# Second and third row-table products moved behind the first two gate/up products, overflow table writes spread over six superblocks

**Profile.** The page is one execution under the profiler, slowest core; times in us unless marked ns, Lnnn a source line. Parts: engine busy times, 40 slices in busy tenths (PEclk is TensorE's granted clock), DMA queues, the critical chain, the costliest instruction groups (busy, mean ns, idle before and its releaser), DMA issues.

```text
span 1101.4 us, 10066 instructions
## 1 busy us (share of the span) xinstructions
PE 968.4 (88%) x3432; PEld 507.8 (46%) x3432; DVE 415.5 (38%) x680; ACT 234.7 (21%) x559; POOL 298.4 (27%) x344
## 2 busy tenths in 40 slices
PE   4898999799987999999999999985996999999910
PEld 3464566344543444445657645555443444444300
DVE  5379999964451122100003412235231212112156
ACT  2321033234583011101103401130110111111111
POOL 6452042324463122100003512111143121121037
PEclk9898999799998999999999999985898999999965
DMA  9410301402001200305100060034697999999562
GB/s 331 149 39 0 115 0 36 118 1 77 1 1 39 76 0 17 137 3 189 50 27 1 1 272 33 39 128 189 253 414 302 395 423 421 393 412 401 206 233 114
DMA packets 46230, 166.12 MB, mean 151 GB/s; under 512 B 8514, under 2 KB 13890, under 8 KB 33892
## 3 DMA queue, kind: packets, MB, share of 16 engines
q1 hardware_dynamic: 39460, 152.88, 36.1%
q0 software_dynamic: 6720, 12.60, 3.1%
HBM read 157.92 MB, written 18.03 MB: 160 GB/s over the span
## 4 chain that ended last, share of the span: by engine, by line
PE 61%; POOL 4%; DVE 3%; issue 3%; ACT 2%; DMA 2%; POOLq 0%; SPq 0%; DVEq 0%; ACTq 0%
PE ps L1592 28%; PE ps L1939 8%; PE ps L1968 7%; PE ps L1942 5%; PE ps L1667 2%; PE ps L1916 2%; PE ps L1692 2%; PE ps L1871 1%; PE ps L1751 1%; PE ps L1740 1%; POOL hres L644 1%; PE ps L1601 1%; POOL hT L746 1%; DMA hT<-h_rows,gidx 1%; PE ps L1836 1%
## 5 line engine op out<-in xcount | busy, mean ns | idle before, releaser
L1592 PE MATMUL ps<-hT,ring 128*128 128x512 f32 (+1 forms) x512 | 171.6, 499 | 1.7 <-ACT hT L900 1.0
L1592 PE MATMUL ps<-ring,hT 128*128 128x512 f32 (+1 forms) x384 | 145.6, 540 | 0.9 <-issue 0.9
L1592 PEld LDWEIGHTS ps<-hT,ring 128*128 128x128 f32 x512 | 100.2, 197 | 71.4 <-issue 62.3
L1179 DVE SCALAR_TENSOR_TENSOR cat<-early,cpar,cat 128x798 f32<-128x798 f32 x120 | 131.0, 1092 | 3.9
L1592 PEld LDWEIGHTS ps<-ring,hT 128*128 128x128 f32 x384 | 72.7, 190 | 71.0 <-issue 68.6
L746 POOL TENSOR_SCALAR hT<-hT,rinv 128x512 f32<-128x512 f32 (+1 forms) x48 | 66.2, 1391 | 84.3 <-DVE rinv L1276 84.3
L1592 PE MATMUL ps<-ring,cat 128*128 128x512 f32 x192 | 83.3, 593 | 0.7 <-ACT cat L1003 0.7
L812 POOL DMA_INDIRECT pair_rows<-hT,sidx x22 | 22.0, 1001 | 182.4 <-DVE hT L1516 181.6
L1250 DVE TENSOR_REDUCE nmax<-ps 128x1 f32<-128x256 f32 x24 | 10.2, 425 | 154.9 <-PE ps L1667 154.9
L753 POOL TENSOR_SCALAR memx<-memx,rinv 128x256 f32<-128x256 f32 x24 | 22.1, 924 | 154.3 <-DVE rinv L1234 154.3
L1968 PE MATMUL ps<-ring,memx 128*64 128x512 f32 (+1 forms) x144 | 59.9, 611 | 0.7 <-DVE memx L1506 0.7
(11 more groups left out here) (259 smaller groups left out, 1457.1 us busy)
## 6 DMA issues: line engine op xcount, KB each, us to landing
ring<-w_down SPq DMA_DIRECT2D x16, 1024.0 KB, 16.8
early<-w_gate SPq DMA_DIRECT2D x12, 1024.0 KB, 10.5
early<-w_up SPq DMA_DIRECT2D x12, 1024.0 KB, 14.2
ring<-w_gate SPq DMA_DIRECT2D x10, 1024.0 KB, 13.1
ring<-w_up SPq DMA_DIRECT2D x10, 1024.0 KB, 16.3
scr<-w_down SPq DMA_DIRECT2D x8, 1024.0 KB, 15.6
cat<-w_down SPq DMA_DIRECT2D x8, 1024.0 KB, 15.3
scr<-w_gate SPq DMA_DIRECT2D x5, 1024.0 KB, 10.3
```

The source lines that it names most:

```text
L1179: ins = v.scalar_tensor_tensor(out=acc[:, c, :], in0=src, scalar=cpar[:, c, k:k + 1], in1=acc[:, c, :], op0=ALU.mult, op1=ALU.add)
L1592: last = t.matmul(out_of(bank), lhs(k), rhs(k), start=(k == 0), stop=(k == KC - 1))
```

**Starting point.**

| what | us |
|---|---|
| time, median of 3 runs | 1100.15 (1097.07 to 1100.38) |
| profiled execution, its own time | 1103.19 |
| its span | 1101.4 |
| TensorE busy in the span | 968.4 (88%) |
| VectorE, ScalarE, GpSimd busy | 415.5, 234.7, 298.4 |
| mean DMA rate over the span | 151 GB/s |

**Reference program.**

```python
def _hier_moe(h, w_rg, b_rg, w_re, b_re, w_gate, w_up, w_down):
    ...
    g_prob = jax.nn.softmax(g_logits, axis=-1)
    grp_1h = jax.nn.one_hot(jnp.argmax(g_logits, -1), N_GROUPS, dtype=jnp.float32)
    p_grp = jnp.sum(g_prob * grp_1h, -1, keepdims=True)
    ...
    top_v, top_i = lax.top_k(e_logits, TOP_K)
    top_w = jax.nn.softmax(top_v, axis=-1) * p_grp
    ...
    for e in range(N_EXPERTS):
        he = jax.nn.silu(t @ w_gate[e]) * (t @ w_up[e])
        y = y + comb[:, e:e + 1] * (he @ w_down[e])
```

**Modification.** The second and third `first` products leave the routing part: TensorE does the second behind the gate/up product of superblock 0 and the third behind that of superblock 1. VectorE makes the second masks ahead of the superblock loop, reads the second table and makes the third masks after its work on superblock 0, and reads the third table after that on superblock 1; the copy that signals `scratch_done` stands behind that. GpSimd waits for each table at the superblock that first needs it, and issues two of the twelve table writes in each of superblocks 3 to 8, not all in superblock 2. The late parts of routing move back by one superblock.

```diff
@@ GpSimd
-            pool.wait_ge(tabs_done, 3)
-            pool.wait_ge(order_ready, 1)
             for m in range(NSB):
+                if m == 1:
+                    pool.wait_ge(order_ready, 1)
+                if m in (1, 2):
+                    pool.wait_ge(tabs_done, m + 1)
                 if m + 2 < NSB:
                     gather(m + 2)
                 if m >= 1:
                     scatter(m - 1)
-                if m == 2:
+                if m == 3:
                     pool.wait_ge(table_init, 16)
+                    pool.wait_ge(slots_ready, 2)
+                if 3 <= m < 3 + NT:
                     for k in range(2):
-                        pool.wait_ge(slots_ready, k + 1)
-                        for i in range(NT):
-                            g.indirect_dma_start(table_dram, bass.IndirectOffsetOnAxis(ap=slots[:, k, i:i + 1], axis=0),
...
+                        g.indirect_dma_start(table_dram, bass.IndirectOffsetOnAxis(ap=slots[:, k, m - 3:m - 2], axis=0),
...
@@ VectorE, routing
-            spread(1)
             bank = full(dve, "order")
             v.tensor_copy(ctl[:, 1 + 2 * LIST:1 + 2 * LIST + NE], bank[0:1, 0:NE]).then_inc(order_ready, 1)
             bank = full(dve, "caps")
-            v.tensor_copy(capr, bank[:, 0:NE])
-            tabled(1)
-            spread(2)
-            tabled(2)
-            v.tensor_copy(belowf, tokf).then_inc(scratch_done, 1)
+            v.tensor_copy(capr, bank[:, 0:NE]).then_inc(route_dve, 1)
@@ VectorE, superblocks
             block_dve_T(0, 0)
+            spread(1)
             for m in range(NSB):
                 if m >= 1:
                     block_dve_hT(m - 1, (m - 1) % 2)
                 block_dve(m, m % 2)
+                if m < 2:
+                    tabled(m + 1)
+                    if m == 0:
+                        spread(2)
+                    else:
+                        v.tensor_copy(belowf, tokf).then_inc(scratch_done, 1)
                 if m + 1 < NSB:
                     block_dve_T(m + 1, (m + 1) % 2)
                 if m >= 1:
                     block_dve_out(m - 1, (m - 1) % 2, (m - 1) // 2)
-                if m == 0:
+                if m == 1:
                     late_slots()
-                elif m == 1:
+                elif m == 2:
                     late_weights()
-                elif m == 2:
+                elif m == 3:
                     late_list()
@@ TensorE
-            first(1)
-            first(2)
...
             block_T(0, 0, 0)
+            pe.wait_ge(route_dve, 6)
             for m in range(NSB):
                 block_gu(m)
+                if m < 2:
+                    first(m + 1)
                 if m >= 1:
                     block_hT(m - 1, (m - 1) % 2)
                 if m + 1 < NSB:
                     block_T(m + 1, (m + 1) % 2, (m + 1) // 2)
                 if m >= 1:
                     block_down(m - 1)
-                if m == 1:
+                if m == 2:
                     late_base()
-                elif m == 2:
+                elif m == 3:
                     late_list()
```

More of the change, by code:

```diff
@@ L226, in plan_banks @@
     take("tr", "firstD")
-    for key in ("firstA", "firstB"):
-        take("pv", key)
-    for key in ("base", "list"):
+    for key in ("firstA", "firstB", "base", "list"):
         place[key] = (7, used[7])
@@ L846, in _ @@
                     scatter(m - 1)
-                if m == 2:
+                if m == 3:
                     pool.wait_ge(table_init, 16)
+                    pool.wait_ge(slots_ready, 2)
+                if 3 <= m < 3 + NT:
                     for k in range(2):
-                        pool.wait_ge(slots_ready, k + 1)
-                        for i in range(NT):
-                            g.indirect_dma_start(table_dram, bass.IndirectOffsetOnAxis(ap=slots[:, k, i:i + 1], axis=0),
-                                                 tvals[:, i, k, :], None, bounds_check=T * NE - 1,
-                                                 oob_is_err=False).then_inc(table_done, 16)
+                        g.indirect_dma_start(table_dram, bass.IndirectOffsetOnAxis(ap=slots[:, k, m - 3:m - 2], axis=0),
+                                             tvals[:, m - 3, k, :], None, bounds_check=T * NE - 1,
+                                             oob_is_err=False).then_inc(table_done, 16)
             scatter(NSB - 1)
@@ L1866, in first @@
                 key = ("firstD", "firstA", "firstB")[m]
-                bank = claim(key)
+                if m < 2:
+                    bank = claim(key)
+                else:
+                    pe.wait_ge(tabs_done, 2)
+                    bank = ps[:, place[key][0], :]
                 for k in range(2):
```

**After the run.** The edit cost 0.83% of the run time.

The changed kernel took 1107.84 us (median of 5 runs, 1106.96 to 1108.04) against 1097.07 us before (1095.40 to 1100.38); ratio 1.0083 with a 95% interval of 1.0057 to 1.0108. It is 6 to 12 us slower. The ratios in this document are not quotients of the medians; the quotients (1.0098 here) lie inside the intervals. The profiled execution took 1108.01 us, its span is 1106.3 us.

The account below looks back on a forecast made before the run. Row tables bound the stretch until 773.5 us, then TensorE and weight loads nearly level. The late load gives 796 + 2.5 + 47 + 4 = 849.5 against 845.49, 4 us later to the end: 1104 us, range 1096 to 1111.

Parts of the forecast that it names:

- The main cause: Sixth expert's gate/up load, waiting for the moved scratch copy, leaves near 796 instead of 773.9 us; all later loads queue behind.
- the number: At the sixth superblock's start: 849.5 us against 845.49 before, 4 us later.
- The two times in the forecast: Sixth expert's load: freeing copy near 796 us, plus 2.5; seventh expert's down weights landed 47 us after that.
- the wait that it named: Before the sixth superblock: TensorE waits for the seventh expert's down weights, then a down product of 4 us, starting at 849.5.
- the 0.58 share of 846 to 860: DMA's busy share there absorbs the backlog that is left, so the 4 us shift stays to the end.
- The term for the second half of the expert part: Behind the sixth superblock: no further loss, the shift of 4 us staying to the end.
- The early start: First superblock starts about 766 instead of 773.5 us; with the two products returning between gate/up products, worth about 2 us.
- The spread writes: Sixth superblock's rows: spreading removes the wait for their 8.78 us gather, but buys nothing, since TensorE waits for weights instead.
- The other side: Late load costs no wait: gather's wait, slow clock and earlier start come off, some 12 us, for 1088; chance of faster 0.14.

**Why the prediction was right in direction and half in size.**

The forecast was 1104 us, 4 us above the 1100 of the kernel before; the change came out 9 us slower (ratio 1.0083, median 1107.84).

**The main cause, forecast and shown.** The buffer of the sixth expert's gate/up weights lies on routing scratch. The change moved the copy that frees it behind the second gate/up product, so the load left 36.6 us after the first table product instead of 15.4, and every later weight load queued behind it. With this delay alone put into the kernel before, and products and table writes left in place, the ratio was 1.0085 (1.0059 to 1.0111), the same as the change's 1.0083. With the change kept and the load let go early, it was 0.9925. On loads in one queue the Trainium skill, "DMA: Bandwidth & Descriptors", section "Queues, rings and completion order", says that each DMA engine takes descriptors in ring order; by that rule the down weights are taken up behind the ten gate/up loads ahead of them, and the trace agrees: those ten landed in the order of their issue, from 796.6 to 822.0 us, and the down weights issued at 799.76 us landed behind them, 25.70 us after their issue.

**Up to the sixth superblock the number held, but the wait was another one.** The forecast let the sixth superblock's gate/up product wait for the seventh expert's down weights, and so start 4 us late. From the end of the first table product its start did move from 87.0 to 91.6 us, 4.6 later. The two times in the forecast were good as well: the late load left 36.6 us after the first table product (37.5 forecast), and the seventh expert's down weights landed 48.9 us behind it (49.5 forecast), at 840.7 us. But the product that needs them began only at 843.37 and did not wait for them, because TensorE had been held earlier: the third superblock's down product waited 6.71 us for the sixth expert's down weights, which landed at 828.3 us, and then took 6.28 us, most of it at the lower clock (granted clock 0.58). The forecast had no term for that wait. By the wait that it named, the sixth gate/up product could have started near 840.7 + 3.44 = 844.1 us, 1.9 us later than before (an estimate from these rows). That the total came out near 4 is luck in part.

**The step that failed: "the 0.58 share of 846 to 860 absorbs the backlog that is left, so the shift stays to the end."** That share was the DMA pause of the old schedule, and in the changed kernel it no longer exists: the stretch shows 0.96, and DMA stays at 1.01 of the time from 860 to 950 us, as it did before (1.02). So the backlog was carried on to the next tight place, the down product of the twelfth superblock, which waited 3.47 us instead of 1.48 and then took 5.31 us instead of 3.65, partly at TensorE's lower clock. Both together are 3.65 us; with the 4.6 they make 8.3 us in the traces, against 9.1 us by the ratio (0.0083 x 1097), and nothing is added behind (the spans, from the first table product on, differ by 8.2). With the late load alone put into the kernel before, the same two places were late, the sixth gate/up by 4.0 us and the end of the twelfth down by 8.5. The term for the second half of the expert part was put at zero and measured 3.65.

**The early start was worth nothing at the third superblock.** Some 2 us were forecast for the first superblock's early start. With the load let go early in the changed kernel, the third gate/up started 40.4 us after the first table against 40.1 before: the first transposes came 9 us sooner, but the two moved products of 2.82 us, VectorE's masks in between, and gate/up products that ran longer at the lower clock (9.76 and 8.78 us, against 8.46 and 7.09) used it up.

**The spread writes bought nothing here, as forecast.** With the twelve table writes put back together in the changed kernel the ratio was 1.0067 (1.0043 to 1.0091), no different from the change's. In the kernel before, spreading them alone did gain, ratio 0.9975: the sixth gate/up started 10.0 us sooner (77.0 against 87.0), but the twelfth superblock's down ended only 3.4 us sooner, because its wait grew from 1.48 to 5.20 us and its product from 3.65 to 6.53 us. Two thirds of what the removed wait gained were given back there: in that trace, too, a load of down weights landed just ahead of the product, at 928.1 us against its start at 928.30.

**The other side was real, but smaller.** The case in which the late load costs nothing was priced at 1088 us, 12 us below the kernel before. Built by letting the load go early, it gave a ratio of 0.9925, 8 us; there too the twelfth superblock's down waited, 3.35 us. The load left 12 us sooner there than in the kernel before, so how much of the 8 us is the change's own is not shown.

**What to carry to other kernels.**

Before moving a late piece of work off a serial stretch, look up which buffers its operands hold and which load waits for them: here operands of two small row-table products lay on a 2 MB weight buffer, and the signal at their end set the start of every later weight load in one queue. Where DMA is busy nearly all the time, as here at 0.96 to 1.02, a pause of the old schedule is no reserve for the new one: the delay travels on to the next place where data was just in time. And a wait removed ahead of such a place was paid back there in part (a gain of 10.0 us shrank to 3.4), so its worth is read behind it.

**What the runs showed that was not expected.**

A wait can be paid for twice. In the changed kernel the down product behind a wait of 6.7 us took 6.28 us, against 3.58 us for one without a wait ahead of it when the load left early, as TensorE had fallen from the upper (2.4 GHz) to the lower level (1.2 GHz) of its clock: its pairs of products start 0.85 us apart there instead of 0.43. At the twelfth superblock a wait of 3.35 us was followed by a product of 6.48 us, one of 1.48 us by one of 3.65. The loss behind the two long waits, 2.7 and 2.8 us, comes on top of them: wait and loss together are 1.4 times the wait in the one case and 1.8 times in the other.

Moving the table products behind a gate/up product halved them, from 5.37 to 2.82 us, because TensorE had its upper clock by then (granted clock 1.00 against 0.50).
